# Second block's norms: unscaled split tiles, the reciprocal root applied where a projection is evicted

### What is the reference?

```python
def rmsnorm(x, g):
    return x * lax.rsqrt(jnp.mean(x * x, axis=-1, keepdims=True) + EPS) * g

# end of the first block
hx = hx + gx2 * _mlp(_modulate(hx, norm2_g[i], sx2, cx2), mlp_w1[i], mlp_w2[i])
x = rmsnorm(hx, final_g)
# second block
for l in range(2):
    h = rmsnorm(x, attn_norm[l])
    c_q, c_kv, k_r, q_d, k_d, v_d = jnp.split(h @ w_in[l], split_at, axis=-1)   # 384, 256, 32, 3 x 512
    o_a = mla_mixer(c_q, c_kv, k_r, ...)            # norms c_q and c_kv first
    q_d, k_d = rmsnorm(q_d, g_dil_q[l]), rmsnorm(k_d, g_dil_k[l])    # per head
    o_b = dilated_attention(q_d, k_d, v_d, rel_bias)
    x = x + jnp.concatenate([o_a, o_b], axis=-1) @ w_out[l]
    u = rmsnorm(x, ffn_norm[l]) @ w_up[l]           # 1024 -> 2 x 2816
    u = conv_along_tokens(u, conv_w[l], taps=3) + conv_b[l]
    g, up = jnp.split(u, 2, axis=-1)
    x = x + (silu(g) * up) @ w_down[l]
```

### What does the change do?

The norms of the residual in the second block no longer write scaled tiles first. A new unit `prep`, put between the last residual units ahead of a norm, multiplies two tiles of `H` by the gain alone, splits them into `AT` and squares them. The reciprocal root is taken in a unit `rstd`, from sums made by a `stat` unit that now stands behind the first panel that uses the tiles, and it multiplies the panels' results where they leave PSUM: VectorE for the latents, ScalarE for the dilated heads (with the root turned to tokens on partitions by `turn_r`). In the feed-forward part this is done for the first four panels (`raw_in`), which VectorE first copies, scaled, into `WORK`; behind them a unit `apply` writes normalized tiles into the other half of `AT`, which the remaining 18 panels of the layer read. The first block's final norm and the second block's first norm share one `stat` of twice the width, and the unit `final` writes the final norm into `H` behind the latents. Units `prep`, `rstd`, `apply` and `final` have no bank of their own.

```diff
+    def factored(name, layer, gain, width=N):
+        return Unit("stat", ("stat", name, layer), name=name, layer=layer, width=width, gain=gain, src="H", dst="RAW",
+                    kts=KT)
+    def prepare(st, n):
+        add("prep", ("prep", st.name, st.layer, n), layer=st.layer, n=n, st=st)
+    def statistic(st):
+        units.append(st)
+        index[st.key] = st
...
+                if after is not None and g == 3 and n:
+                    prepare(after, n - 1)
...
+            if after is not None and n:
+                prepare(after, n - 1)
...
-    mlp(1, False)
-    norm("fin", 0, N, "final_g", dst="H")
+    st = factored("attn", 0, "attn_norm", 2 * N)
+    mlp(1, False, after=st)
 
     for l in range(2):
-        norm("attn", l, N, "attn_norm")
+        prepare(st, 3)
+        add("rstd", ("rstd", "attn", l), layer=l, st=st)
         for n in range(3):
             pan = panel("w_in_2", l, 0, KT, n * PW, PW if n < 2 else 160)
             add("latent", ("latent", l, n), layer=l, n=n, panel=pan)
+            if n == 0:
+                statistic(st)
+            elif n == 1:
+                add("turn_r", ("turn_r", l), layer=l, st=st)
+        if l == 0:
+            add("final", ("final",), st=st)
...
-        project_out("w_out_2", l, None, False)
-        norm("ffn", l, N, "ffn_norm")
+        st = factored("ffn", l, "ffn_norm")
+        project_out("w_out_2", l, None, False, after=st)
+        prepare(st, 3)
+        add("rstd", ("rstd", "ffn", l), layer=l, st=st)
         groups = (4, 4, 3)
 
         def ffn_up(g, pairs):
@@ -353,7 +381,13 @@
                 for up in (0, 1):
                     pan = panel("w_up_2", l, 0, KT, (up * FF_PAIRS + n) * PW)
                     add("conv", ("conv", l, g, i, up), layer=l, n=n, i=i, g=g, up=up, panel=pan, c=l * FF_PAIRS + n)
-
+                    if g + i + up == 0:
+                        statistic(st)
+                    elif g == 0 and i == up == 1:
+                        add("apply", ("apply", "ffn", l), layer=l, width=N, gain="ffn_norm", src="H", dst="AT", kts=KT,
+                            st=st)
+        after = factored("attn", 1, "attn_norm") if l == 0 else None
...
-        while put_at + 2 < c.users[0] and units[put_at + 1].kind == "stat":
+        while put_at + 2 < c.users[0] and units[put_at + 1].kind in ("stat", "apply", "prep"):
...
+        def raw_cols(st):
+            return (N, 2 * N) if st.name == "ffn" else (0, N)
...
+                elif k == "prep":
+                    st = x.st
+                    lo, hi = raw_cols(st)
+                    for kt in prep_tiles(x):
+                        consumed(act, h_tile_unit(pos, kt).u)
+                        nc.scalar.activation(AT[:, 0, kt, lo:hi], H[:, kt, 0:N], ACT.Identity, scale=raw_gain(st, kt))\
+                            .then_inc(raw_high, 1)
+                    for kt in prep_tiles(x):
+                        if st.width == 2 * N:
+                            step(nc.scalar.activation(SQ[:, kt, N:2 * N], H[:, kt, 0:N], ACT.Square,
+                                                      scale=par("final_g", kt)))
+                            settle()
+                        nc.scalar.activation(SQ[:, kt, 0:N], H[:, kt, 0:N], ACT.Square).then_inc(squares_ready, 1)
+                    if not exp_set:
+                        act.preload_act_table_set("natural_log_exp_and_others")
+                        exp_set = True
...
+                elif k == "rstd":
+                    st = x.st
+                    filled(act, st.u)
+                    consumed(act, stats_by_n[st.n - 1].u)
+                    if st.width == 2 * N:
+                        step(nc.scalar.activation(LNV[:, 0:N], bank[:, st.u % BANKS, 0:N], ACT.Ln, bias=eps[:, 0:1]))
+                        settle()
+                        all_normed(act, stats_by_n[st.n - 2])
+                        nc.scalar.activation(RSTD[:, st.n % 2, 0:N], LNV[:, 0:N], ACT.Exp, scale=-0.5)\
+                            .then_inc(rstd_ready, 1)
+                        act.wait_ge(final_var, 1)
+                        step(nc.scalar.activation(RSTD[:, st.n % 2, N:2 * N], LNV[:, N:2 * N], ACT.Ln,
+                                                  bias=eps[:, 0:1]))
+                        settle()
+                        nc.scalar.activation(RSTD[:, st.n % 2, N:2 * N], RSTD[:, st.n % 2, N:2 * N], ACT.Exp,
+                                             scale=-0.5).then_inc(final_rstd, 1)
+                    else:
+                        step(nc.scalar.activation(LNV[:, 0:N], bank[:, st.u % BANKS, 0:N], ACT.Ln, bias=eps[:, 0:1]))
+                        settle()
+                        all_normed(act, stats_by_n[st.n - 2])
+                        nc.scalar.activation(RSTD[:, st.n % 2, 0:N], LNV[:, 0:N], ACT.Exp, scale=-0.5)\
+                            .then_inc(rstd_ready, 1)
+                elif k == "turn_r":
+                    filled(act, x.u)
+                    copy(RT[:, x.layer, :], b[:, 0:N].rearrange("p (t c) -> p t c", t=TB)[:, :, 0])\
+                        .then_inc(bank_drained[x.u % BANKS], 1)
+                elif k == "apply":
+                    for kt in range(KT):
+                        act.wait_ge(scaled, x.scaled + kt + 1)
+                        copy(AT[:, 0, kt, 0:N], WORK[:, kt, 0:N]).then_inc(norm_high, 1)
+                elif k == "stat" and x.dst == "RAW":
+                    pass
...
-                    copy(DQKV[:, :, x.n * PW:(x.n + 1) * PW], b.rearrange("p (t c) -> p t c", t=TB))\
-                        .then_inc(bank_drained[x.u % BANKS], 1)
+                    consumed(act, index[("turn_r", x.layer)].u)
+                    for tb in range(TB):
+                        ins = nc.scalar.activation(DQKV[:, tb, x.n * PW:(x.n + 1) * PW], b[:, tb * PW:(tb + 1) * PW],
+                                                   ACT.Identity, scale=RT[:, x.layer, tb:tb + 1])
+                        if tb == 0:
+                            step(ins)
+                        else:
+                            ins.then_inc(bank_drained[x.u % BANKS], 1)
...
                 elif k == "conv":
-                    filled(act, x.u)
+                    o, mid = conv_out(x), conv_mid(x)
+                    if x.raw_in:
+                        consumed(act, x.u)
+                    else:
+                        filled(act, x.u)
+                        mid = b.rearrange("p (a t) -> p a t", a=2)
                     exp_set = False
...
-                        consumed(act, x.u)
+                        taps_wait(act, x)
                         nc.scalar.activation(PT[:, x.c % 2, :], PR[:, x.conv % 4, :], ACT.Tanh, scale=0.5)\
                             .then_inc(tanh_ready, 1)
...
+                elif k == "prep":
+                    st = x.st
+                    lo, hi = raw_cols(st)
+                    for kt in prep_tiles(x):
+                        dve.wait_ge(raw_high, st.raw + kt + 1)
+                        V.scalar_tensor_tensor(AT[:, 1, kt, lo:hi], H[:, kt, 0:N], raw_gain(st, kt),
+                                               AT[:, 0, kt, lo:hi].bitcast(F32), ALU.mult, ALU.subtract)\
+                            .then_inc(mod_ready, 1)
+                elif k == "rstd":
+                    st = x.st
+                    p, sums = st.n % 2, bank[:, st.u % BANKS, :]
+                    last = bank_drained[st.u % BANKS]
+                    dve.wait_ge(rstd_ready, st.n + 1)
+                    settle()
+                    ins = newton(RSTD[:, p, 0:N], sums[:, 0:N], eps[:, 0:1], LNV[:, 0:N])
+                    if st.width == 2 * N:
+                        step(ins)
+                        settle()
+                        step(V.tensor_tensor(LNV[:, 0:N], RSTD[:, p, 0:N], RSTD[:, p, 0:N], ALU.mult))
+                        settle()
+                        V.tensor_tensor(LNV[:, N:2 * N], sums[:, N:2 * N], LNV[:, 0:N], ALU.mult).then_inc(final_var, 1)
+                        dve.wait_ge(final_rstd, 1)
+                        step(newton(RSTD[:, p, N:2 * N], LNV[:, N:2 * N], eps[:, 0:1], LNV[:, 0:N]))
+                        settle()
+                        ins = V.tensor_tensor(RSTD[:, p, N:2 * N], RSTD[:, p, N:2 * N], RSTD[:, p, 0:N], ALU.mult)
+                    ins.then_inc(last, 1)
+                    consumed(dve, st.u)
+                elif k == "latent":
+                    filled(dve, x.u)
+                    r = rstd_of(x.norm)
+                    if x.n < 2:
+                        V.tensor_tensor(CQ[:, 2 * x.n:2 * x.n + 2, :], b.rearrange("p (a t) -> p a t", a=2),
+                                        over_tokens(r, 2), ALU.mult).then_inc(drained, 1)
+                    else:
+                        step(V.tensor_tensor(CQ[:, 4, :], b[:, 0:N], r, ALU.mult))
+                        consumed(dve, index[("turn_r", x.layer)].u)
+                        for tb in range(TB):
```

(115 more changed lines are left out.)

15 lines of the change are left out of this document (8 added, 7 removed).

### Where does the old version spend its time?

One profiled execution on the slowest core, in us unless ns is written; L12 is line 12 of the kernel. 1 busy time (PEld: TensorE's weight loads), 2 busy tenths in 40 slices (PEclk: granted clock), 3 DMA queues, 4 the chain that ended last, 5 costly groups with the idle time before them and its releaser, 6 DMA issues.

```text
span 1987.3 us, 32096 instructions
## 1 busy us (share of the span) xinstructions
PE 1805.1 (91%) x12422; PEld 1600.1 (81%) x12422; DVE 1103.4 (56%) x2093; ACT 837.9 (42%) x1579; POOL 282.9 (14%) x195
## 2 busy tenths in 40 slices
PE   4799999899999989987789997888999988889998
PEld 2697778688888869954689996777999977789998
DVE  0526654644443453345566554485878645858775
ACT  1426553423232342244344443454545434645543
POOL 2200002100000121100000001411422116023221
PEclk9899989999999989988789997989999989999999
DMA  9325562433333333334346651522566516226663
GB/s 291 107 64 187 185 181 96 110 100 94 99 95 96 96 105 97 107 107 132 102 131 189 189 166 37 155 84 65 149 184 184 145 51 181 58 64 175 186 181 96
DMA packets 405877, 254.55 MB, mean 128 GB/s; under 512 B 8064, under 2 KB 404640, under 8 KB 405728
## 3 DMA queue, kind: packets, MB, share of 16 engines
q1 hardware_dynamic: 404576, 248.80, 42.6%
q0 software_dynamic: 1152, 3.71, 0.7%
HBM read 251.36 MB, written 1.11 MB: 127 GB/s over the span
## 4 chain that ended last, share of the span: by engine, by line
PE 81%; DVE 10%; ACT 3%; issue 2%; DMA 2%; POOL 2%; SPq 0%; DVEq 0%; ACTq 0%; POOLq 0%
PE bank L1709 63%; PE bank L1810 4%; PE bank L1793 4%; PE bank L1802 3%; PE bank L1732 2%; DVE WORK L1471 2%; DMA raw<-ada_w 1%; PE bank L1761 1%; DVE TOK L1618 1%; ACT parts L1071 1%; PE bank L1738 1%; PE bank L1688 1%; DVE TOK L1613 1%; PE bank L1788 1%; DVE parts L897 1%
## 5 line engine op out<-in xcount | busy, mean ns | idle before, releaser
L1709 PE MATMUL bank<-AT,parts 128*128 128x256 f32 (+1 forms) x4656 | 692.1, 311 | 31.1 <-DVE AT L883 16.2
L1709 PEld LDWEIGHTS bank<-AT,parts 128*128 128x128 f32 x4656 | 640.6, 195 | 82.1 <-issue 33.1
L1071 ACT ACTIVATE parts<-raw 128x1024 fp32r<-128x1024 f32 (+1 forms) x368 | 368.0, 1040 | 330.0 <-PE bank L1709 319.2
L897 DVE TENSOR_TENSOR parts<-raw,parts 128x1024 fp32r<-128x1024 f32 (+2 forms) x300 | 414.9, 1409 | 151.4 <-ACT parts L1071 151.3
L1709 PE MATMUL bank<-HID,parts 128*128 128x256 f32 (+1 forms) x2592 | 401.7, 318 | 9.1 <-DVE HID L1419 9.1
L1709 PEld LDWEIGHTS bank<-HID,parts 128*128 128x128 f32 x2592 | 369.1, 193 | 39.9 <-DVE HID L1419 9.7
L1709 PE MATMUL bank<-parts,AT 128*128 128x256 f32 (+1 forms) x2208 | 283.6, 291 | 38.8 <-POOL parts L897 19.2
L1709 PEld LDWEIGHTS bank<-parts,AT 128*128 128x128 f32 x2208 | 277.5, 199 | 46.0 <-issue 33.1
L897 POOL TENSOR_TENSOR parts<-raw,parts 128x1024 fp32r<-128x1024 f32 x68 | 168.2, 2481 | 490.7 <-ACT parts L1071 490.5
L1023 POOL TENSOR_TENSOR WORK<-WORK 128x256 f32<-128x256 f32 (+1 forms) x33 | 43.4, 1315 | 720.9 <-ACT WORK L1103 718.8
L1589 DVE SCALAR_TENSOR_TENSOR H<-bank,MOD,H 128x256 f32<-128x256 f32 x120 | 52.6, 480 | 154.9 <-PE bank L1709 154.9
(11 more groups left out here) (146 smaller groups left out, 1383.8 us busy)
## 6 DMA issues: line engine op xcount, KB each, us to landing
raw<-mlp_w SPq DMA_DIRECT2D x128, 512.0 KB, 4.2
raw<-ada_w SPq DMA_DIRECT2D x96, 512.0 KB, 4.6
raw<-w_up SPq DMA_DIRECT2D x88, 512.0 KB, 4.7
raw<-w_in SPq DMA_DIRECT2D x32, 512.0 KB, 4.7
raw<-w_down SPq DMA_DIRECT2D x32, 512.0 KB, 4.5
raw<-odd_w_in SPq DMA_DIRECT2D x24, 512.0 KB, 3.8
raw<-w_out SPq DMA_DIRECT2D x16, 512.0 KB, 4.1
raw<-even_w_in SPq DMA_DIRECT2D x12, 512.0 KB, 4.4
```

Of the source, the lines that this page charges most:

```text
L897: ng.tensor_tensor(chunk_part(c, 1), chunk_raw(c), chunk_part(c, 0).bitcast(F32), ALU.subtract)\
L1071: return nc.scalar.activation(o, i, ACT.Copy)
L1709: ins = MM(out, stay, move, start=kt == 0 and i == 0, stop=kt == kts - 1 and i == 2)
```

### How long did it take before?

| | |
|---|---|
| median of 3 runs | 1990.83 us (1990.55 to 1994.98) |
| profiled execution, its own time | 1989.11 us |
| its span in the trace | 1987.3 us |
| TensorE matmul busy | 1805.1 us (91%) |
| VectorE busy | 1103.4 us (56%) |
| ScalarE busy | 837.9 us (42%) |
| GpSimd busy | 282.9 us (14%) |
| chain that ended last, by engine | TensorE 81%, VectorE 10%, ScalarE 3%, issue 2%, DMA 2%, GpSimd 2% |
| mean granted TensorE clock | 0.945 |

### What happened to the run time?

Slower: a run takes 0.55% more time than it did.

| | before | after |
|---|---|---|
| median | 1990.69 us (4 runs) | 2002.12 us (4 runs) |
| after to before | | 1.0055, 95% interval 1.0036 to 1.0074 |
| span of the profiled execution | 1987.3 us | 2001.2 us |
| TensorE matmul busy | 1805.1 us | 1801.2 us |
| VectorE, ScalarE, GpSimd busy | 1103.4, 837.9, 282.9 us | 1115.3, 845.8, 279.3 us |

The account below looks back on a forecast made before the run. TensorE was taken to bound the kernel around the norms, idling during each norm and pacing behind its tiles. 32 us gained less 20 lost gave about 12 us faster: 1978 us, range 1964 to 1991.

Parts of the forecast that it names:

- Both halves: Whole kernel: 32 us gained at the attention norms and 20 us lost at the feed-forward norms.
- the old gap: Kernel before, last MLP product to end of latents: 46.6 us (1187.89 to 1234.52), 35.9 us in the second layer.
- TensorE bounds the stretch around a norm: Around the norms: TensorE runs unbroken until a residual unit ends, idles during the norm, then paces behind the normalized tiles.
- The gain of the attention norms: Attention norms: tiles prepared during the residual units let the latents start at once, gaining 20 and 12 us.
- The length of the new path: Attention norms after the change: 26.5 and 24 us, with one set of sums and short waits for root and weights.
- the feed-forward loss: Feed-forward norms: late sums, weights and applied tiles outweigh the old norm's 12 us; 10 us lost per layer, 20 in all.
- Sums, matmul by ones and late weights: Feed-forward norm: sums queue behind GpSimd's weight parts, the third panel's weights come late; about 10 us with the matmul by ones.
- The wait for the tiles with the slow fifth panel: Feed-forward norm: applied tiles wait behind the fourth panel in every queue and the fifth panel paces behind them; another 12 us.
- pacing behind the tiles: Fifth feed-forward panel: it paces behind the applied tiles as before, within the 12 us put on tiles and panel.
- The strongest way to the other side: Convolution panels: VectorE falls behind by four scaled copies and the applied tiles; another 10 us lost per layer, giving 1999 us.

### Why was the prediction wrong?

The change moves the reciprocal root of a norm from in front of the products to where their results leave PSUM. The forecast was 12 us faster, from 32 us gained at the two attention norms less 20 us lost at the two feed-forward norms. Measured was 11 us slower. The main cause is the feed-forward part: with the change at the attention norms alone the kernel took 1969.42 us, so that part gains 20 us, and putting the feed-forward part with it, 2002.12 us, costs 33 us. Both halves had the right sign, and both terms of the sum were mis-sized in the same direction: the gain by 11 us, because the old gap was measured from a wrong start, and the loss by 13 us, because the waits were longer than estimated and the lower clock behind them was left out in part.

1. That TensorE bounds the stretch around a norm and that the first products behind the attention norm (the latents) would start at once was right. After the change the first latent panel follows the last residual panel without a wait in both layers.

2. The gain of the attention norms was put at 20 and 12 us; it is 12.7 and 8.6 by the traces, 20 us by the run. The first step that failed is where the old gap began. I took the end of the last MLP product as 1187.89 us, where the chain of waits leaves TensorE for ScalarE. But the chain follows GpSimd's sums over the tiles of the earlier panels, and TensorE was at work on the fourth residual panel meanwhile. Its own timeline in the kernel before says so:

```profile
1191.80 1.84 PE L1709 MATMUL bank<-HID,parts 128*128 128x256 f32 x14
1194.00 2.40 PE L1761 MATMUL bank<-WORK,ones 128*128 128x256 f32 x10 [0.37 <-POOL WORK L1023]
1202.97 4.04 PE L1761 MATMUL bank<-WORK,ones 128*128 128x256 f32 x10 [6.57 <-POOL WORK L1023]
1211.04 1.48 PE L1709 MATMUL bank<-AT,parts 128*128 128x256 f32 x4 [4.04 <-DVE AT L883]
```

The residual products end at 1193.6, so 5.8 us of the supposed gap were a panel of useful products, and 4.3 us in the second layer (a shorter panel). That is 10 of the 11 us by which the gain was too large (the 168 products of the gap, put at 20.4 us, are 20.3 us at the rate used, which changes nothing). The length of the new path was put nearly right: 26.5 and 24 us from the last residual product to the end of the latents, measured 28.0 and 22.9.

3. The second step that failed is the size of the feed-forward loss. It was put at 10 us per layer; it is 17.0 and 15.6, from the end of the output projection to the eviction of the fifth feed-forward panel. The waits forecast are the ones that the traces show, but each term was too small. In the first layer TensorE waits 3.46 us for GpSimd's sums of squares, 5.37 us ahead of the third panel for its split weights, which stand behind the root in the queues of ScalarE and VectorE, and 10.41 us ahead of the fifth panel for the first normalized tile. With the short ones it idles 19.6 us, against 5.9 us in the kernel before: 13.7 of the 17.0 us lost. Sums, matmul by ones and late weights were put at 10 us and are 3.46 + 4.04 (from the first matmul by ones to the second panel) + 5.37 = 12.9. The wait for the tiles with the slow fifth panel was put at 12 us and is 10.41 + 3.9 = 14.3: the scaled copy of the fourth panel began 2.5 us after its products had ended, since VectorE was still at the third panel.

   The lower clock behind the waits was left out, or taken for something else. The granted clock was 0.50 of 2.4 GHz, the lower level, over the matmul by ones, which took 4.61 us; where GpSimd's sums were made first, so that nothing was waited for, it took 2.32 us at a granted 1.00. The second panel took 6.7 us and the third and fourth 13.0 us, against 5.9 and 11.7 us at the full clock, another 2 us that the sum does not have. And the 3.9 us by which the fifth panel is slow were put down to pacing behind the tiles; TensorE is busy in 9.38 of its 9.80 us there at a granted 0.65, so they are mostly the clock. That this term came out near was in part luck: the panels behind the old norm are slow in the same way (granted 0.78).

4. What held TensorE is shown by taking the waits away. Letting VectorE make one weight part, so that GpSimd's sums came at once, brought the kernel from 2002.12 to 1994.41 us. Putting the third panel's weights ahead of the root as well brought it to 1983.81 us, faster than before the change (ratio 0.9969, 0.9958 to 0.9981). Leaving out the applied tiles, in the changed kernel without these two moves, gave 1980.96 us. Per layer that is about 4, 5 and 11 us. The first two are matters of order: the three kernels have the same number of instructions, each move gives one weight part per layer from GpSimd to VectorE, and the rest is the place in each engine's queue. They bring back 18 of the 33 us. The other 14 us stay, and with them a wait of 10.61 us for the applied tiles.

5. The strongest way to the other side was named as VectorE falling behind by the scaled copies and the applied tiles, 1999 us. The time came out near that, but only the third wait can be of this kind: the first two went, but for 2.04 us, with VectorE's work no smaller. For the third it is in part so. VectorE was not full: from the third panel's start to the fifth's it was busy 18.7 of 23.4 us, 80%, and in the kernel before, over the third to fifth panels, where TensorE ran almost without a pause, 15.1 of 17.7 us, 85%. In between it waited for ScalarE, which waited for VectorE's copy. But the 18.7 us stand against 11.7 us of products for the third and fourth panels, so in this order VectorE's work is the longer of the two there. Nor can the tiles be put anywhere: applied two panels earlier, the kernel took 1997.89 us, because the tiles then stood ahead of the third panel's copy and the fifth panel's weights, and TensorE waited 9.65 us for those instead of 10.41 us for the tiles. So for the third wait the place alone is not the cause: the tiles are 6 us of VectorE's queue, and four weight buffers give TensorE only two panels of lead, 11.7 us at its full rate. Leaving the tiles out takes away their work and their place together, so how much of this wait is work and how much is place stays open. Whether the tiles spread in pieces over several panels would fit was not tried.

### What carries over to other kernels?

A norm's factor that is moved to the eviction frees the products ahead of it, but the root, the sums and the evictions that wait for it then stand in the same in-order queues as the work that feeds the next products (here the splitting of weights), and each such queue must be walked unit by unit: what stands ahead of the next panel's operand, and does it wait for the root? Where the panels behind are short against that chain, keep the norm in front, or put the feeding work ahead of the wait; here two such moves brought back 18 us of the 33 lost at the feed-forward norms, and keeping the norm in front there, with the change at the attention norms alone, gave the fastest of the kernels measured, 1969.42 us. The length of a gap is to be read from the bottleneck engine's own timeline, from the end of its last product, and not from where the chain of waits leaves it.

### What did the runs show of the hardware?

VectorE adds the taps of the convolution along the tokens in pairs of instructions. A pair whose instructions each read two operands in SBUF took 0.88 us by itself and 3.03 us when GpSimd began a weight part (the low part of split weights) in its midst; with one operand in PSUM the pair took 0.87 us beside GpSimd. Timeline of the changed kernel:

```profile
1388.62 0.88 DVE L1866 SCALAR_TENSOR_TENSOR PR<-WORK,PAR,PR 128x255 f32<-128x255 f32 x2
...
1397.36 3.03 DVE L1866 SCALAR_TENSOR_TENSOR PR<-WORK,PAR,PR 128x255 f32<-128x255 f32 x2
1397.50 2.60 POOL L987 TENSOR_TENSOR parts<-raw,parts 128x1024 fp32r<-128x1024 f32 x1 [3.90 <-ACT parts L1168]
```

The Trainium skill, page "SBUF — State Buffer", section "SBUF: two separate sides", says that VectorE and GpSimd share a pair of ports as an exclusive lock, which a VectorE operation with two SBUF inputs needs against a GpSimd operation that reads SBUF, and that the later one is held up until the other is done. The traces agree: the pair ends 0.3 us after GpSimd's 2.60 us, and the pair with an operand in PSUM is not held.

What was not expected is how little it matters where the two engines meet. With the scaled panels left in PSUM the taps fell from 3.02 to 0.87 us and the VectorE weight part behind them rose from 1.21 to 2.59 us, and the kernel took 2000.22 us (ratio to before 1.0053, 1.0038 to 1.0068), not to be told from the full change.

The clock was lower behind the waits: after the 3.46 us for the sums the granted clock was 0.50, over the third and fourth panels, after 5.37 us, 0.89 on average, and over the fifth panel, after 10.41 us of idling, 0.65 on average. The Trainium skill, page "TensorE: Matmul & The Clock Gate", section "What's actually happening", gives 1.2 and 2.4 GHz as the two rates of the array; ten matmuls of one shape in 4.61 us at a granted 0.50, against 2.32 us at 1.00, agree with that.
